# Prompt attention of a decoder step: TensorE turns a block's weights ahead of the scores two blocks on

**Profile.** The page is one execution under the profiler, slowest core; times in us unless marked ns, Lnnn a source line. Parts: engine busy times, 40 slices in busy tenths (PEclk is TensorE's granted clock), DMA queues, the critical chain, the costliest instruction groups (busy, mean ns, idle before and its releaser), DMA issues.

```text
span 2125.8 us, 43188 instructions
## 1 busy us (share of the span) xinstructions
PE 1877.3 (88%) x17058; PEld 1647.2 (77%) x17058; DVE 780.2 (37%) x1200; ACT 722.0 (34%) x1056; POOL 174.3 (8%) x321
## 2 busy tenths in 40 slices
PE   4999995999999978979878988788769599999998
PEld 1647994999999978977433767677539599999997
DVE  3993333333322333156477222222223423333222
ACT  4432333333332223244333644344111333333222
POOL 2100122000000221010010000000004200000000
PEclk9899996999999988989677999999768799999999
DMA  8775321222222221212442899899851122222222
GB/s 233 261 265 177 95 86 30 79 84 84 79 68 81 82 86 50 79 50 90 133 134 90 272 393 349 322 345 381 318 186 50 35 84 79 85 83 67 82 81 72
DMA packets 245680, 302.86 MB, mean 142 GB/s; under 512 B 10451, under 2 KB 195774, under 8 KB 245438
## 3 DMA queue, kind: packets, MB, share of 16 engines
q1 hardware_dynamic: 241504, 292.14, 41.6%
q10 hardware_dynamic: 3142, 8.11, 1.1%
q0 software_dynamic: 928, 1.06, 0.2%
HBM read 293.89 MB, written 7.37 MB: 142 GB/s over the span
## 4 chain that ended last, share of the span: by engine, by line
PE 72%; DMA 8%; SPq 5%; DVE 4%; issue 4%; ACT 3%; POOL 2%; DVEq 0%; POOLq 0%; ACTq 0%
PE ps L538 54%; PE ps L464 5%; DMA kpg<-in_cache_k 4%; SPq L415 3%; PE ps L491 2%; SPq L422 2%; PE ps L778 1%; DMA vpg<-in_cache_v 1%; PE ps L829 1%; PE ps L926 1%; PE ps L815 1%; DMA xcm<-in_x_sample 1%; PE ps L684 1%; PE ps L767 1%; PE ps L677 1%
## 5 line engine op out<-in xcount | busy, mean ns | idle before, releaser
L538 PE MATMUL ps<-hr,ws 128*128 128x288 f32 x5760 | 796.7, 301 | 60.4 <-DVE hr L1838 60.4
L538 PEld LDWEIGHTS ps<-hr,ws 128*128 128x128 f32 x5760 | 787.9, 193 | 70.3 <-issue 37.4
L1832 DVE TENSOR_TENSOR ws<-raw,ws 128x1024 fp32r<-128x1024 f32 x200 | 234.8, 1175 | 715.4 <-ACT ws L1219 715.4
L1219 ACT ACTIVATE ws<-raw 128x1024 fp32r<-128x1024 f32 x200 | 201.5, 1009 | 709.6 <-PE ps L538 651.9
L538 PE MATMUL ps<-gr,ws 128*128 128x288 f32 x2112 | 281.9, 296 | 0.0
L538 PEld LDWEIGHTS ps<-gr,ws 128*128 128x128 f32 x2112 | 281.7, 189 | 0.0
L1399 ACT ACTIVATE kTs<-ps 128x512 f32<-128x512 f32 x256 | 140.0, 596 | 184.5 <-PE ps L464 184.3
L464 PE MATMUL ps<-identz,kpg 128*128 128x128 f32 x1024 | 147.3, 291 | 35.1 <-DMA kpg<-in_cache_k 33.8
L464 PEld LDWEIGHTS ps<-identz,kpg 128*128 128x128 f32 x1024 | 119.7, 149 | 59.5 <-ACT kTs L1399 29.5
L491 PE MATMUL ps<-raw,cond 128*32 128x256 f32 x896 | 87.5, 484 | 28.8 <-DMA raw<-in_w_ada_mix 23.3
L538 PE MATMUL ps<-hg,ws 128*128 128x288 f32 x768 | 104.1, 299 | 3.1 <-DVE mark L1825 3.1
(11 more groups left out here) (320 smaller groups left out, 1588.9 us busy)
## 6 DMA issues: line engine op xcount, KB each, us to landing
kpg<-in_cache_k SPq DMA_DIRECT2D x128, 512.0 KB, 5.8
vpg<-in_cache_v SPq DMA_DIRECT2D x128, 512.0 KB, 5.9
raw<-in_ffn_w SPq DMA_DIRECT2D x88, 512.0 KB, 3.8
raw<-in_w_ada_mix SPq DMA_DIRECT2D x48, 512.0 KB, 5.2
raw<-in_w_ada_ffn SPq DMA_DIRECT2D x48, 512.0 KB, 4.3
raw<-in_ffn_w SPq DMA_DIRECT2D x48, 384.0 KB, 3.3
raw<-in_w_ada_kv SPq DMA_DIRECT2D x16, 512.0 KB, 4.9
raw<-in_ssm_w_glu SPq DMA_DIRECT2D x16, 512.0 KB, 4.1
```

The source lines that it names most:

```text
L538: last = mm(ps[:, 4 * s + 2 * tile + h, 0:HALF], ws[:, wslot, w, k, :], src[:, k0 + k, v, h * HALF:(h + 1) * HALF], start=first, stop=(end ...
L1219: A(ws[:, w, 0, 0:nk, :].rearrange("p k n -> p (k n)"), raw[:, slot, 0:nk, :].rearrange("p k n -> p (k n)"), ACT.Copy).then_inc(slab_high, 1)
L1832: TT(f(ws[:, w, 1, 0:nk, :]), f(raw[:, slot, 0:nk, :]), f(ws[:, w, 0, 0:nk, :]).bitcast(F32), ALU.subtract).then_inc(raw_done[slot], 1)
```

**Timings so far.**

| what | us |
|---|---|
| median of 3 runs | 2120.58 (2113.07 to 2125.02) |
| the profiled execution's own time | 2127.41 |
| its span | 2125.8 |
| TensorE busy over the span | 1877.3 (88%) |
| VectorE busy over the span | 780.2 (37%) |
| TensorE busy, stretch 1050 to 1172 us | 97.58 of 122.00 |
| VectorE busy, same stretch | 90.38 of 122.00 |
| ScalarE busy, same stretch | 40.65 of 122.00 |

**Reference program.**

```python
def diff_attn_prompt(q, k, v, lam):
    ...                                    # q in 4 blocks of Q_BLOCK = 128 rows
    def block(args):
        qi, i = args
        s = jnp.einsum('bqhmd,bkhmd->bhmqk', qi, k, preferred_element_type=F32) * ATTN_SCALE
        qpos = i * Q_BLOCK + jnp.arange(Q_BLOCK)
        s = jnp.where(kpos[None, :] <= qpos[:, None], s, -jnp.inf)
        p = jax.nn.softmax(s, axis=-1)
        w = p[:, :, 0] - lam * p[:, :, 1]
        return jnp.einsum('bhqk,bkhd->bqhd', w.astype(v.dtype), v)
```

**Modification.** In each step of the prompt attention TensorE's call for the turn of block i moves ahead of its call for the scores of block i+2. Nothing else is changed: the instructions, the buffers, the semaphores and the order of every other engine stay.

```diff
@@ -835,11 +835,11 @@
                     for i in range(QB):
                         if i == 1 and not (first and hp == 0):
                             head_values(h - 1, 1 - hp)
+                        block_weights(h, i)
                         if i < QB - 2:
                             block_scores(h, hp, i + 2)
                         elif not (final and hp):
                             block_scores(h + 1, 1 - hp, i + 2 - QB)
-                        block_weights(h, i)
                         ada_slots((2, 1, 1, 2, 1, 1, 0, 0)[hp * QB + i])
                         if hp and i == QB - 1:
                             mod_rows_turned(FRONT + k)
```

**Outcome.** The edit cost 1.6% of the run time.

| | kernel before | with the change |
|---|---|---|
| median, us | 2121.2 (2113.07 to 2125.02, 4 runs) | 2156.88 (2151.92 to 2163.01, 4 runs) |
| profiled execution, us | 2127.41 | 2155.32 |
| its span, us | 2125.8 | 2153.7 |
| ratio of the times | | 1.0164, 95% interval 1.0132 to 1.0196 |

The change made the kernel slower by 35.7 us by the medians. Timed again later beside two other kernels, it took 2153.90 us against 2125.51, ratio 1.0126 (1.0099 to 1.0154).

A forecast was written before the change was run, and what follows sets the result against it. The prediction took the loop between TensorE and VectorE in the prompt attention to set the pace. Losses of 3.6 us per head, 3.0 in every other, over about seven and a half heads gave 25 us: 2146 us, range 2132 to 2160.

The forecast's parts named there:

- the sum of 25 us: Prompt attention: 3.6 us lost per head, 3.0 in every other, mean 3.3 over about seven and a half heads.
- a fall of the clock: Prompt attention: if more idle time in TensorE lowers the granted clock of 0.75, the loss grows; no size given.
- its largest term: Step to block 1 of the next head: turn and scores less VectorE's copy, about 1.6 us per head.
- the four terms: Losses per head: block 0 about 0.6 us, block 1 about 1.6, block 2 0.9, block 3 0.5; together 3.6.
- The term of block 1: Next head's block 1: turn 1.11 and scores up to 1.22, less a copy somewhat over 0.42, about 1.6 us.
- the discount: Every other head, with more modulation slots on TensorE and the path already partly through it: 3.0 us instead of 3.6.
- The way to the other side: Prompt attention: earlier turn helps copies and product with the values, TensorE's idle time swallows late scores; about 2116 us.

**Why the prediction was right, and where its terms were off.**

**The main cause.** The prediction said slower by 25 us (2146, range 2132 to 2160); measured were +35.7 us (2156.88) and, in a second timing of the same kernel, +28.4 us (2153.90). The cause was named: with the turn first, the scores of block i+2 stand behind TensorE's wait for the weights of block i, and the loop between the engines becomes weights, turn, scores, maxima, weights. VectorE's wait for scores in the prompt attention rose from 13.6 to 43.1 us, by 29.5, and that stage grew from 128.07 to 156.80 us, by 28.7. With TensorE kept busy by extra products in either order, so that both had nearly full clock, the new order still took 137.43 us there and the old one 114.22: the order alone costs 23.2 us, of which VectorE's longer waits for scores make 20.9 (31.7 against 10.8). The size came out partly by luck: the sum of 25 us put nothing down for a fall of the clock and yet held durations at the low clock in its largest term, as shown below.

**Wait and turn share the cost.** With the old order kept and only the wait for the weights put ahead of the scores, the stage took 143.19 us, +15.1. The other 13.6 us come when the turns too go in front of the scores: their own time, and a clock of 0.71 instead of 0.73. The prediction counted wait and turn together, as turn plus scores less VectorE's copy.

**Block by block.** The table gives the time from the start of the maxima of one block to that of the next, in a head in which the clock was high for most of the time (granted clock 0.79 or more), in us: the second head in each kernel, and the last one with the wait moved alone. The column of a block is the step that ends at its maxima (block 0: from the maxima of block 3 of the head before); the last column is one head.

| kernel | block 0 | block 1 | block 2 | block 3 | head |
|---|---|---|---|---|---|
| before | 3.51 | 3.04 | 2.84 | 4.08 | 13.47 |
| change | 4.33 | 5.03 | 3.61 | 4.40 | 17.37 |
| forecast of the loss | 0.6 | 1.6 | 0.9 | 0.5 | 3.6 |
| loss | 0.82 | 1.99 | 0.77 | 0.32 | 3.90 |
| wait moved alone | 3.86 | 3.99 | 3.80 | 4.24 | 15.89 |
| change, TensorE kept busy | 4.33 | 4.05 | 3.61 | 4.46 | 16.45 |
| before, TensorE kept busy | 3.52 | 3.04 | 2.84 | 3.95 | 13.35 |
| loss, both kept busy | 0.81 | 1.01 | 0.77 | 0.51 | 3.10 |

Three of the four terms hold within 0.3 us. The term of block 1 was short: 1.6 for 1.99. The forecast took the turn of four tiles and the scores with 256 columns at 1.11 and 1.22 us, and about 0.7 us off for the copy beside them; in the kernel before that copy, between the weights of block 3 and the maxima of block 1, takes 0.55:

```profile
1117.71 0.55 DVE L1963 COPY wtT<-ps 128x384 f32<-128x384 f32 x1
1118.18 0.42 DVE L1944 TENSOR_TENSOR ps<-ps,tri 128x256 f32<-128x256 f32 x1
```

With 0.55 the term would be 1.78, and both this step and that of block 0 (0.82 for 0.62) cost another 0.2 us beyond the durations. The durations of 1.11 and 1.22 us are those of the low clock; at the high one they are 0.66 and 0.70. So this term held low-clock time from the start: the step took 5.03 to 5.06 us in all seven heads of the changed kernel that have it and 4.05 to 4.08 once TensorE was kept busy, and at equal clock it lost 1.01 us (0.66 and 0.70 less 0.55, and again 0.2).

**The step that was off: the discount.** The prediction took 3.0 us instead of 3.6 for every other head, since "the path already partly ran through" TensorE's modulation slots there. Between the ends of the scores of block 3 of one head and the next, these heads grew from 16.5, 16.0 and 16.6 us to 20.5, 20.4 and 20.5, by 4.1 on average: no discount at all. The overlap was there, though. In these heads the step from the maxima of block 2 to those of block 3, in which TensorE does two slots (L491) and the product with the values (L829), took 6.87, 6.27 and 6.86 us before and 6.61, 5.89 and 6.32 after: it lost nothing, 0.4 us less on average. TensorE's rows of such a step before show no idle time:

```profile
1103.60 1.65 PE L815 MATMUL ps<-kh,qh 64*128 64x384 f32 x4
1105.18 0.47 PE L464 MATMUL ps<-identz,e 128*128 128x128 f32 x1
1105.58 1.94 PE L491 MATMUL ps<-raw,cond 128*32 128x256 f32 x16
1107.45 3.01 PE L829 MATMUL ps<-wtT,vh 128*128 128x512 f32 x8
1110.39 1.13 PE L815 MATMUL ps<-kh,qh 64*128 64x512 f32 x4
```

The changed order only puts another turn (block 1, 0.4 us) ahead of the last scores and takes that of block 0 (0.5 us) out. What outweighed the gain was the step of block 2, 1.4 us longer where 0.9 had been taken, with scores of 1.65 us at the low clock in place of 0.92 at the high one, and that of block 1, 2.0 us longer. At equal clock, with TensorE kept busy in both orders, heads with more slots lost 2.8 us and the others 3.1, so the discount is real, but 0.3 us and not 0.6. Over all seven intervals of the change itself the loss was 27.5 us, 3.9 each, where 3.3 had been taken.

**The clock.** The prediction named a fall of the clock as a way to a larger loss and put nothing into the sum. The granted clock of the stage went from 0.74 to 0.71 (0.70 in the second run), and the part of the loss that is not there at equal clock is 28.7 less 23.2, 5.5 us (8.1 by the second run), from one profiled execution of each kernel. So the forecast of 25 us stands above what the order alone cost and below what order and clock cost together. The rest of the distance to +35.7 us is not explained by the stage: in the profiled executions it grew by 28.7 and 31.3 us, and the total was +35.7 in one timing and +28.4 in the other, which is scatter that no run explains.

**The way to the other side** that the prediction gave, copies and the product with the values coming sooner, would have shown at the steps where the values are multiplied. With the new order in the first two of a head's four steps alone, which hold that product, the kernel took 2132.74 us against 2123.44: slower as well. With it in the last two alone it took 2141.86 us.

**What to carry to other kernels.**

An engine that executes in program order does better, as this kernel shows, to issue what feeds another engine's next step ahead of its own wait for that engine's present step. Here scores of 0.5 to 1.7 us, moved behind waits of up to 2.8 us, cost 3.9 us per head, though TensorE had idle time in plenty. To size such a swap, add the durations that now lie between the other engine's two steps, take off what that engine itself does meanwhile, and add a little for the handing over (0.2 us in each of two steps here). Where the first engine already sets the pace of a step, the swap can be free in that step (here such a step lost nothing), but a discount for it has to be read step by step. Take the durations at the clock that will be granted after the change, and write down for each which level it was read at.

**What the runs showed of the hardware.**

The help from extra products was not expected in that size. In the stage of the kernel before, the granted clock is 0.74 on average; 2 us windows of it read as follows.

```profile
1112.00:1114.00 2.00, 0.90 (x12) 0.30 (x4) 1.86 (x5) 0.51 (x1) 0.35 (x1) 1.00 0.23 35
1114.00:1116.00 2.00, 1.09 (x11) 0.48 (x11) 1.92 (x5) 0.94 (x4) 0.00 (x0) 0.87 0.66 231
1116.00:1118.00 2.00, 1.74 (x10) 0.66 (x6) 1.87 (x6) 0.81 (x4) 0.00 (x0) 0.50 0.26 31
1118.00:1120.00 2.00, 2.00 (x22) 1.09 (x23) 1.81 (x7) 0.44 (x2) 0.00 (x0) 0.78 0.59 236
```

TensorE was busy for 0.90 and 1.09 of 2.00 us, the clock then fell from full (2.4 GHz) to half (1.2 GHz), and it rose again within the fourth window, in which TensorE was busy throughout. The Trainium skill, "TensorE: Matmul & The Clock Gate", Part 1 (and "A second HAM failure mode" in it), says that the clock has these two states and that idle time between bursts of work brings the low one; the trace agrees, with 1.00 and 0.50 in these rows and fractions only where a window holds a change. Eight small products of no use per head raised the clock of that stage from 0.74 to 0.96 and made the whole kernel faster, 2110.04 us against 2125.51, ratio 0.9931 (0.9904 to 0.9958). In the new order 18 of them per head raised it from 0.71 to 0.97 and gave 19.4 us of stage time back. In the head read there, the extra products fit into time in which TensorE waited anyway: its turns still found the weights not ready, for another 0.84 and 0.81 us.
